# A float32 expert kernel: the scatter as a one-hot product of split results, the gates gathered by TensorE

## What was changed

`weighted` (one-hot times gate) becomes `twice` (one-hot alone). It is turned as before, and the result is kept as fp32r in `back`. The expert's output is split into two fp32r parts: ScalarE writes `ye_hi` from PSUM, VectorE writes `ye_lo`, the difference. The scatter multiplies `back` with both parts (fp32r) where it made one f32 product. The gates are now gathered per slot by TensorE (`gate_slots`, a product of `twice` with one column of the gates, between the gate and the up projection), copied from PSUM by VectorE, and multiplied into the product of silu and up by one scalar_tensor_tensor. ScalarE copies the transposes in two halves, `back` and `turned`. `column` moves to an outer scope; its text is as before.

```diff
@@ -431,11 +434,14 @@
 
         xe = carve(work, 2048, 2, KD, 2 * SLOTS)
         pick = carve(work, 4096, 2, TT, 2 * SLOTS)
-        weighted = carve(work, 4608, 2, TT, 2 * SLOTS)
+        twice = carve(work, 4608, 2, TT, 2 * SLOTS)
         silu = carve(work, 5120, 2, HALF)
         he = carve(work, 5632, 2, HALF)
-        turned = carve(work, 6144, 2, 512)
-        ye = carve(work, 7168, 2, 512)
+        turned = carve(work, 6144, 2, HALF)
+        back = carve(slot_mem, 6656, 2, T)
+        ye_hi = carve(slot_mem, 7168, 2, 512)
+        ye_lo = carve(slot_mem, 8192, 2, 512)
+        gate_of = carve(small, 100, 2, 1)
 
         silu_all = carve(work, 8192, TT, D_EXPERT)
         he_all = carve(work, 9216, TT, D_EXPERT)
@@ -1096,7 +1106,7 @@
                     b = e % 2
                     pe.wait_ge(he_ready[l], seen(he_ready[l]))
                     for t in range(TT):
-                        pe.transpose(gate_bank[:, HALF + t * P:HALF + (t + 1) * P], weighted[:, b, t, :], ident[:, :])
+                        pe.transpose(gate_bank[:, HALF + t * P:HALF + (t + 1) * P], twice[:, b, t, :], ident[:, :])
                     for k in range(2):
                         mm = pe.transpose(gate_bank[:, k * P:(k + 1) * P], he[:, b, k * P:(k + 1) * P], ident[:, :])
                     mm.then_inc(he_turned[l], 1)
@@ -1116,25 +1126,35 @@
                             mm.then_inc(moe_used[l], 1)
                     mm.then_inc(down_done[l], 1)
 
+                def gate_slots(e, gate):
+
+                    b = e % 2
+                    pe.wait_ge(twice_ready[l], seen(twice_ready[l]))
+                    for t in range(TT):
+                        pe.matmul(up_bank[:, HALF:HALF + 1], twice[:, b, t, :], column(gates, t, gate), start=t == 0,
+                                  stop=t == TT - 1)
+
                 def scatter(e, first, last):
 
                     b = e % 2
                     pe.wait_ge(ye_ready[l], seen(ye_ready[l]))
                     for t in range(TT):
-                        for c in range(2):
-                            rows = slice(SLOTS * c, SLOTS * c + SLOTS)
-                            mm = pe.matmul(y_bank[t][c][:, :], turned[rows, b, HALF + t * P:HALF + (t + 1) * P],
-                                           ye[rows, b, :], start=first, stop=last)
-                            if t == 0 and last:
-                                mm.then_inc(y_half, 1)
+                        for part in (ye_hi, ye_lo):
+                            for c in range(2):
+                                rows = slice(SLOTS * c, SLOTS * c + SLOTS)
+                                mm = pe.matmul(y_bank[t][c][:, :], back[rows, b, t * P:(t + 1) * P], part[rows, b, :],
+                                               start=first and part is ye_hi, stop=last and part is ye_lo)
+                                if t == 0 and last and part is ye_lo:
+                                    mm.then_inc(y_half, 1)
                     if last:
                         mm.then_inc(moe_out, 1)
 
-                def expert(e, p, first=False, next_=True):
+                def expert(e, p, gate, first=False, next_=True):
                     b = e % 2
                     if b == 0 and not first:
                         pe.wait_ge(xe_ready[l], seen(xe_ready[l], 2))
                     project(e, p, 0, gate_bank, gate_done[l])
+                    gate_slots(e, gate)
                     project(e, p, 2, up_bank, up_done[l])
                     if next_:
                         if b == 0:
@@ -1150,14 +1170,15 @@
                     down_expert(e)
 
                 for b in range(2):
-                    expert(b, 0, first=True)
+                    expert(b, 0, b, first=True)
                 with seen.loop(PAIR_ROUNDS, [(s, 32) for s in moe_loaded] + [
-                        (slots_ready[l], 2), (xe_ready[l], 4), (he_ready[l], 4), (turned_ready[l], 4), (ye_ready[l], 4)]):
+                        (slots_ready[l], 2), (xe_ready[l], 4), (he_ready[l], 4), (turned_ready[l], 4), (ye_ready[l], 4),
+                        (twice_ready[l], 4)]) as i:
                     for p in (1, 0):
                         for b in range(2):
-                            expert(b + 2, p)
+                            expert(b + 2, p, 4 * i + (4 - 2 * p + b))
                 for b in range(2):
-                    expert(N_EXPERTS - 2 + b, 1, next_=False)
+                    expert(N_EXPERTS - 2 + b, 1, N_EXPERTS - 2 + b, next_=False)
                 scatter(N_EXPERTS - 1, False, True)
 
             def whole_experts(l):
@@ -1568,11 +1589,14 @@
                     if next_:
                         copy_xe(l, 1 - p, b, turn_bank[0])
                     act.wait_ge(he_turned[l], seen(he_turned[l]))
-                    act.activation(turned[:, b, :], h_bank[0][:, :], ACT.Copy).then_inc(turned_ready[l], 1)
+                    act.activation(back[:, b, :], h_bank[0][:, HALF:2 * HALF], ACT.Copy)
+                    act.activation(turned[:, b, :], h_bank[0][:, 0:HALF], ACT.Copy).then_inc(turned_ready[l], 1)
+                    act.wait_ge(down_done[l], seen(down_done[l]))
+                    act.activation(ye_hi[:, b, :], turn_bank[1][:, :], ACT.Copy).then_inc(ye_high[l], 1)
 
                 for b in range(2):
                     expert(b, 0)
-                with seen.loop(PAIR_ROUNDS, [(gate_done[l], 4), (gathered[l], 4), (he_turned[l], 4)]):
+                with seen.loop(PAIR_ROUNDS, [(gate_done[l], 4), (gathered[l], 4), (he_turned[l], 4), (down_done[l], 4)]):
                     for p in (1, 0):
                         for b in range(2):
                             expert(b, p)
@@ -2203,23 +2223,28 @@
                 def expert(e, b, p, next_=True):
                     if b == 0 and next_:
                         pick_slots(l, e + 2, 1 - p)
-                    twice = slot_row.rearrange("p (o s) -> p o s", o=1).broadcast_to([P, 2, SLOTS])
+                    both = slot_row.rearrange("p (o s) -> p o s", o=1).broadcast_to([P, 2, SLOTS])
                     for t in range(TT):
-                        dve.tensor_scalar(weighted[:, b, t, :].rearrange("p (c s) -> p c s", c=2), twice, column(slot_of, t, e), column(gates, t, e),
-                                          ALU.is_equal, ALU.mult)
+                        ins = dve.tensor_scalar(twice[:, b, t, :].rearrange("p (c s) -> p c s", c=2), both,
+                                                column(slot_of, t, e), None, ALU.is_equal)
+                    ins.then_inc(twice_ready[l], 1)
                     dve.wait_ge(silu_ready[l], seen(silu_ready[l]))
                     dve.wait_ge(up_done[l], seen(up_done[l]))
-                    dve.tensor_tensor(he[:, b], h_bank[1][:, 0:HALF], silu[:, b], ALU.mult).then_inc(he_ready[l], 1)
+                    dve.tensor_copy(gate_of[:, b], h_bank[1][:, HALF:HALF + 1]).then_inc(gate_copied[l], 1)
+                    dve.wait_ge(gate_copied[l], seen(gate_copied[l]))
+                    dve.scalar_tensor_tensor(out=he[:, b], in0=h_bank[1][:, 0:HALF], scalar=gate_of[:, b], in1=silu[:, b],
+                                             op0=ALU.mult, op1=ALU.mult).then_inc(he_ready[l], 1)
                     if b == 1 and not next_:
                         mix_input()
                         if l < DEPTH - 1:
                             split()
-                    dve.wait_ge(down_done[l], seen(down_done[l]))
-                    dve.tensor_copy(ye[:, b, :], turn_bank[1][:, :]).then_inc(ye_ready[l], 1)
+                    dve.wait_ge(ye_high[l], seen(ye_high[l]))
+                    dve.tensor_tensor(ye_lo[:, b, :], turn_bank[1][:, :], ye_hi[:, b, :].bitcast(F32), ALU.subtract)\
+                        .then_inc(ye_ready[l], 1)
 
                 for b in range(2):
                     expert(b, b, 0)
-                with seen.loop(PAIR_ROUNDS, [(silu_ready[l], 4), (up_done[l], 4), (down_done[l], 4)]) as i:
+                with seen.loop(PAIR_ROUNDS, [(silu_ready[l], 4), (up_done[l], 4), (ye_high[l], 4), (gate_copied[l], 4)]) as i:
                     for p in (1, 0):
                         for b in range(2):
                             expert(4 * i + (4 - 2 * p + b), b, p)
```

More of the change, by code:

```diff
@@ L267, in program @@
         silu_ready = [sem(f"silu_ready{l}") for l in range(DEPTH)]
+        twice_ready = [sem(f"twice_ready{l}") for l in range(DEPTH)]
+        gate_copied = [sem(f"gate_copied{l}") for l in range(DEPTH)]
+        ye_high = [sem(f"ye_high{l}") for l in range(DEPTH)]
         he_ready = [sem(f"he_ready{l}") for l in range(DEPTH)]
@@ L563, in _, with column @@
             pool.wait_ge(gb_loaded, 2 * 16 * 10)
+        def column(table, t, e):
+            return table[:, t, e:e + 1] if isinstance(e, int) else table[:, t, bass.ds(e, 1)]
         def mm3(pe, dst, left, right, start, stop):
@@ L2188, in mix_input @@
                                              op0=ALU.mult, op1=ALU.add).then_inc(x_mixed, 1)
```

(2 more changed lines are left out.)

## What the kernel has to compute

```python
gates = jnp.sum(jax.nn.one_hot(idx, N_EXPERTS) * w[..., None], axis=1)
h = silu(einsum('td,edf->etf', xt, w1)) * einsum('td,edf->etf', xt, w3)
h = h * gates.T[:, :, None]
y = einsum('etf,efd->td', h, w2)
```

## Where the time went without the edit

| | before |
|---|---|
| time, median of 3 runs | 1914.53 us (1912.47 to 1915.82) |
| the profiled execution: its own time, its span | 1914.3 us, 1912.6 us |
| busy share of the span: PE, PEld, DVE, ACT | 94%, 70%, 48%, 32% |
| stretch 1390 to 1440 us (experts): PE busy, granted clock, DMA share, GB/s | 50.00 us, 1.00, 1.01, 422 |
| one expert on PE, from scatter to scatter (timeline, 1416.01 to 1430.84 us) | 14.83 us |
| ACT L1571 `turned`, 128x512, mean | 593 ns |
| ACT L1567 `silu`, 128x256, mean | 383 ns |
| DVE L2218 `ye`, 128x512, mean | 691 ns |
| DVE L2212 `he`, 128x256, mean | 424 ns |
| DVE L2208 `weighted`, 128x128, mean | 339 ns |

### Profiler output for the unedited kernel

One profiled execution on the slowest core, in us unless ns is written; L12 is line 12 of the kernel. 1 busy time (PEld: TensorE's weight loads), 2 busy tenths in 40 slices (PEclk: granted clock), 3 DMA queues, 4 the chain that ended last, 5 costly groups with the idle time before them and its releaser, 6 DMA issues.

```text
span 1912.6 us, 24169 instructions
## 1 busy us (share of the span) xinstructions
PE 1800.2 (94%) x9722; PEld 1333.1 (70%) x9722; DVE 921.5 (48%) x1278; ACT 611.6 (32%) x750; POOL 249.0 (13%) x158
## 2 busy tenths in 40 slices
PE   6999999999999999999998778999998989999996
PEld 5888777888788878777886437755554767755553
DVE  3654666554655464758447894511114245511113
ACT  3543443444344444435434112201112443201010
POOL 1000451000100018020001341000000651000000
PEclk9999999999999999999999778999999999999998
DMA  7555532555455555074545003799995522799993
GB/s 274 179 188 186 198 111 89 198 198 178 183 200 186 193 180 185 14 256 179 182 169 203 1 0 132 302 421 421 422 422 231 200 91 110 299 421 421 421 422 125
DMA packets 59711, 420.44 MB, mean 220 GB/s; under 512 B 6737, under 2 KB 6737, under 8 KB 10225
## 3 DMA queue, kind: packets, MB, share of 16 engines
q1 hardware_dynamic: 55728, 404.78, 54.7%
q0 software_dynamic: 3904, 14.55, 2.2%
HBM read 418.25 MB, written 1.05 MB: 219 GB/s over the span
## 4 chain that ended last, share of the span: by engine, by line
PE 82%; DVE 11%; ACT 3%; issue 2%; POOL 2%; DMA 1%; DVEq 0%; POOLq 0%; ACTq 0%
PE hh L1087 12%; PE y L567 9%; PE y L569 9%; PE y L568 9%; PE hh L567 8%; PE hh L569 8%; PE hh L568 8%; PE turn L1113 6%; PE y L1126 3%; PE turn L1011 3%; DVE w_lo L1629 2%; ACT w_hi L1241 1%; PE turn L683 1%; DVE work L2056 1%; DVE work L2065 1%
## 5 line engine op out<-in xcount | busy, mean ns | idle before, releaser
L1629 DVE TENSOR_TENSOR w_lo<-raw,w_hi 128x2048 fp32r<-128x2048 f32 x163 | 370.6, 2290 | 152.6 <-ACT w_hi L1241 152.5
L1241 ACT ACTIVATE w_hi<-raw 128x2048 fp32r<-128x2048 f32 x193 | 364.4, 1911 | 64.5 <-DMA raw<-units 64.5
L567 PE MATMUL hh<-w_hi,xt_hi 128*128 128x512 f32 x704 | 279.6, 397 | 1.1 <-DVE xt_lo L1733 0.9
L569 PE MATMUL hh<-w_hi,xt_lo 128*128 128x512 f32 x704 | 275.1, 391 | 0.0
L568 PE MATMUL hh<-w_lo,xt_hi 128*128 128x512 f32 x704 | 274.9, 390 | 0.0
L502 POOL TENSOR_SCALAR rstd<-moments 128x1 f32<-128x1 f32 x20 | 25.5, 1276 | 1461.1 <-DVE moments L1719 1461.1
L567 PE MATMUL y<-w_hi,xt_hi 128*128 128x512 f32 (+1 forms) x480 | 192.9, 402 | 8.6 <-DVE xt_lo L1733 4.2
L569 PE MATMUL y<-w_hi,xt_lo 128*128 128x512 f32 (+1 forms) x480 | 188.5, 393 | 0.0
L568 PE MATMUL y<-w_lo,xt_hi 128*128 128x512 f32 (+1 forms) x480 | 188.3, 392 | 0.0
L567 PEld LDWEIGHTS hh<-w_hi,xt_hi 128*128 128x128 f32 x704 | 132.7, 188 | 29.3 <-DVE xt_lo L1733 2.2
L569 PEld LDWEIGHTS hh<-w_hi,xt_lo 128*128 128x128 f32 x704 | 132.6, 188 | 28.3
(11 more groups left out here) (298 smaller groups left out, 2214.2 us busy)
## 6 DMA issues: line engine op xcount, KB each, us to landing
raw<-units SPq DMA_DIRECT2D x289, 1024.0 KB, 10.5
late<-units SPq DMA_DIRECT2D x96, 1024.0 KB, 11.3
ln_gb<-ln_g POOLq DMA_DIRECT2D x6, 512.0 KB, 3.9
ln_gb<-ln_b POOLq DMA_DIRECT2D x6, 512.0 KB, 5.4
x_rows<-x POOLq DMA_DIRECT2D x2, 512.0 KB, 10.8
work<-window_matrices POOLq DMA_DIRECT2D x1, 1024.0 KB, 11.3
ln_gb<-ln_mix_g POOLq DMA_DIRECT2D x2, 512.0 KB, 4.4
ln_gb<-ln_mix_b POOLq DMA_DIRECT2D x2, 512.0 KB, 5.1
```

The lines of the kernel that those rows point to most:

```text
L567: pe.matmul(dst, left[0], right[0], start=start, stop=False)
L569: return pe.matmul(dst, left[1], right[0], start=False, stop=stop)
L1241: act.activation(hi[r][:, :], raw[r][:, :], ACT.Copy).then_inc(hi_ready, 1)
L1629: dve.tensor_tensor(lo[r][:, :], raw[r][:, :], hi[r][:, :].bitcast(F32), ALU.subtract)\
```

## On the chip

Run time stayed within half a per cent, up by 0.3%.

| | before | after |
|---|---|---|
| time, median | 1914.57 us (1912.47 to 1917.25, 8 runs) | 1920.68 us (1918.73 to 1921.86, 8 runs) |
| ratio to before, 95% interval | | 1.003 (1.0019 to 1.0041) |
| the profiled execution's span | 1912.6 us | 1919.6 us |
| one expert on TensorE, scatter to scatter | 14.83 us | 14.72 us |

The account below looks back on a forecast made before the run. The prediction took TensorE to set the pace of both expert stages. 32 x (0.75 - 0.80), about -2 us, and +2.6 us at the two layer ends cancel, giving 1914.5 us, range 1905 to 1925.

Parts of the forecast that it names:

- no change: Whole kernel: the per-expert saving and the layer-end cost cancel, leaving 1914.5 us; chance of "same" 0.42.
- The split scatter saves 0.80 us per expert: Scatter on TensorE: four steps of 0.23 us plus 0.21 us tiling change replace 1.92 us, saving about 0.80 us per expert.
- The strongest counter-case: Scatter: split products on 64 rows do not pair, eight 0.23 us steps save nothing, 32 x 0.65 us makes 1935 us.
- The gate product costs about 0.75 us per expert: Between the projections on TensorE: four records, 0.45 us, plus two tiling changes of 0.1 to 0.2 us each.
- The other engines' extra work hides: Expert stages: ScalarE's and VectorE's extra work hides behind the projections and the scatter, adding no time.
- Some 1.3 us more at the end of each layer: Layer end: last output passes ScalarE, then VectorE; last two experts' gate copy is unhidden; +2.6 us for both layers.

## Afterwards

### Why the prediction was right about one expert and wrong at the end of the first layer

The prediction was 1914.5 us with 1905 to 1925 us as its range and "no change" as the likeliest case. The kernel took 1920.68 us: inside the range, but 0.3% slower than before, and clear of the scatter between runs (ratio 1.0019 to 1.0041). That the range holds the time is partly luck: the repeated expert came out 0.06 us better than forecast, about 2 us over 32 experts, and the end of the first layer at least 4 us worse.

**Main cause.** At the end of the first of the two expert layers VectorE has to make the low part of the next stage's first weight block before the low part of the last expert's output, in program order. That weight part needs the high part from ScalarE, and the change put a wait for the last down product, and `ye_hi`, ahead of it on ScalarE. So VectorE stood idle for 5.64 us and then did 2.29 us of work that nobody needed yet, while TensorE waited 5.4 us for the last scatter. With ScalarE's one weight block moved ahead of that wait, and nothing else altered, the kernel took 1913.26 us, level with before (ratio 0.9994 to 1.0012). With only that wait added to the kernel before, it took 1919.56 us, 5.8 us more than before. The idle time had a small price of its own: after 5.42 us of it the last scatter took 2.07 us at a granted clock of 0.50, the lower level (1.2 GHz); with the weight block moved ahead it took 1.19 us after 1.42 us of idle time, at 1.00 (2.4 GHz). The Trainium skill, "TensorE: Matmul & The Clock Gate", Part 1, gives these two levels, the lower one after an idle stretch; these two scatters agree.

**The split scatter saves 0.80 us per expert: right.** The products on 64 rows do run in pairs; from the scatter to the down product it is 1.12 us instead of 1.92 us, and with the split scatter alone an expert takes 14.03 us instead of 14.83 us, the kernel 1894.68 us. The strongest counter-case, that the pairs would not form (1935 us), did not happen. Its sum was off as well: eight steps of 0.23 us make 1.84 us, 0.13 us more than the 1.71 us of before, and with the gate product's 0.75 us that is 0.88 us an expert, about 1943 us.

**The gate product costs about 0.75 us per expert: right in kind, 0.06 us too much.** With the gate product alone an expert takes 15.51 to 15.52 us, so it costs 0.69 us: four records 0.11 us apart make 0.45 us, and about 0.24 us is left, by subtraction, for the two changes of tiling. The Trainium skill, "TensorEngine Tiling (Array Packing)", Key Properties, says that a change of the tiling mode drains TensorE; those 0.24 us fit that, though no run here changes the tiling alone.

**The other engines' extra work hides: right inside the stage.** Between the experts TensorE shows no wait for ScalarE or VectorE in the waits view of the kernel after; 14.72 us is 14.83 + 0.69 - 0.80.

**Some 1.3 us more at the end of each layer: the step that failed.** It counted the length of the new chain (two operations in place of one copy, and a gate copy that nothing hides in the last two experts) and took both layers to be alike. In the second layer, behind which nothing follows, the term holds: TensorE's idle time before the last scatter grew from 0.79 to 1.42 us, and the last two experts take 13.81 us each instead of 13.66 us, 0.26 us worse than the -0.11 us of the others, together 1.15 us. The whole second layer came out 0.11 us shorter. In the first layer the idle time is 5.42 us instead of 1.42 us, the last scatter starts 3.84 us later behind the second last than before, and the layer is 4.59 us longer. What was missed is not the length of an operation but its place: the diff shows ScalarE waiting for the down product, and among its unchanged lines VectorE's split ahead of `ye_lo`; ScalarE's split comes next behind the experts, in code that the diff does not show. The trace before held the warning: VectorE's `w_lo` there began after 0.91 us of waiting for ScalarE's `w_hi`, and its end left 0.79 us before the output's copy could start.

**What is not settled.** Of the 7.0 us between the two profiles, 4.59 us are the first expert layer and 1.48 us the stage behind it. That second amount is not shown to come from the wait. The table gives, for the one profiled execution of each kernel, TensorE's idle time before the last scatter of the first layer, the mean granted clock in the first and in the next 10 us behind the `rstd` of the first norm after that layer, and the length of the stage from there to the last norm ahead of the second expert layer:

| kernel | idle, us | clock, first 10 us | clock, next 10 us | stage, us |
|---|---|---|---|---|
| before | 0.79 | 0.66 | 1.00 | 151.91 |
| after | 5.42 | 0.50 | 0.84 | 153.39 |
| before, with the one wait added | 5.16 | 0.50 | 0.84 | 153.11 |
| gate product with the f32 scatter | 0.79 | 0.54 | 0.84 | 153.19 |
| split scatter without the gate product | 5.42 | 0.52 | 1.00 | 151.62 |
| after, with the weight block moved ahead | 1.42 | 0.50 | 0.90 | 151.37 |

The three long stages are those with the lower clock (0.84) in the second 10 us, but the idle time does not decide which they are: the gate product with the f32 scatter has the idle time of the kernel before and a long stage, the split scatter without the gate product has that of the changed kernel and a short one. Two of the expectations put some 1.5 us down to a low clock after the longer idle time; the runs do not bear that out, and what sets this clock stays open. The 1.06 us ahead of the experts lie in code that the change does not touch, and there the six executions range from 1188.45 to 1191.12 us. The two expert layers together lose about 4.5 us, which the interval of the 6.1 us (3.6 to 7.8 us, from the ratios) includes; whether the change costs more than that is not shown.

### What to carry to other kernels

When a change puts a new wait on an engine, look at what that engine does next and who waits for it, also in code that the diff does not show; repeat this for the last round of a loop, where the next stage's work has been pulled forward. On an engine that works in program order, early work (here the low part of a weight block for the next stage) turns into a wait as soon as its producer is moved behind the critical result. And judge two halves of a change apart: here one half alone was worth -1.0% and the other +1.3%, which the change as a whole hid.

### What the runs showed of the hardware that was not expected

The expert weights ran at 421 to 422 GB/s and a DMA share of 1.01 with experts of 14.83, 14.72 and 14.03 us alike (1390 to 1440 us), and at 405 GB/s in the same stretch with experts of 15.51 us. An expert's six blocks of 1024 KB are 6.29 MB, so 15.51 us ask for 406 GB/s and 14.03 us for 448 GB/s: about 422 GB/s is what this stream gets, and a faster expert asks for more than arrives. The difference showed only in the landing time, the median from issue to landing: at 14.03 us per expert (the split scatter without the gate product) it grew from 9.4 to 20.8 us within one layer, in the kernel before from 9.0 to 11.3 us. TensorE had no wait for a block; the ring holds twelve blocks, two experts ahead.
